# Eight or six buffers in place of two for the scaled chunks of an RMS norm in a transformer layer

### What does this kernel compute?

```python
def rms_norm(x, g):
    xf = x.astype(jnp.float32)
    y = xf * lax.rsqrt(jnp.mean(xf * xf, axis=-1, keepdims=True) + EPS)
    return (y * g.astype(jnp.float32)).astype(x.dtype)

def modulate(h, shift, scale):
    return h * (1.0 + scale) + shift

def trunk_layer(x, mod, lp, k_ctx=None, v_ctx=None):
    sh1, sc1, g1, sh2, sc2, g2, sh3, sc3, g3 = mod
    h = modulate(rms_norm(x, lp['g_ff1']), sh1, sc1)
    x = x + 0.5 * g1 * swiglu(h, lp['w_ff1_in'], lp['w_ff1_out'])
    h = modulate(rms_norm(x, lp['g_mix']), sh2, sc2)
    proj = h @ lp['w_in']
    ...
    x = x + g2 * (merged @ lp['w_out'])
    h = modulate(rms_norm(x, lp['g_ff2']), sh3, sc3)
    x = x + 0.5 * g3 * swiglu(h, lp['w_ff2_in'], lp['w_ff2_out'])
    return x, k, v
```

### What does the change do?

The list of steps stays as it is. The four other norms of the first stage use the eight buffers that norm 0 has; the second and third stage's norms use six buffers in memory that lies behind those eight. Chunk c now waits for the modulation of chunk c-8 or c-6; the first chunks of a norm wait for the norm before it in the same stage to have given back the buffer. The six buffers lie on memory that the value projection of the context tokens uses afterwards, so its copy on ScalarE first waits for the end of the second stage's last norm.

```diff
--- before.py
+++ after.py
@@ -88,7 +88,8 @@
 class Norm:
 
 
-    def __init__(self, i, stage, tile, sq, sc, mo, bufs=2):
+
+    def __init__(self, i, stage, tile, sq, sc, mo, bufs):
         self.i = i
         self.stage = stage
         self.tile = tile
@@ -97,10 +98,10 @@
         self.mo = [mo[c % len(mo)] for c in range(8)]
         self.bufs = bufs
 
-NORMS = [Norm(0, 0, 0, "va", "v", "av", bufs=8), Norm(1, 0, 1, "a", "v", "a")]
-NORMS += [Norm(t, 0, t, "pppppppa", "vvvp", "a") for t in (2, 3, 4)]
-NORMS += [Norm(5 + t, 1, t, "pa", "vvvp", "a") for t in range(5)]
-NORMS += [Norm(10 + t, 2, t, "pa", "v" if t < 2 else "vvvp", "a") for t in range(4)]
+NORMS = [Norm(0, 0, 0, "va", "v", "av", 8), Norm(1, 0, 1, "a", "v", "a", 8)]
+NORMS += [Norm(t, 0, t, "pppppppa", "vvvp", "a", 8) for t in (2, 3, 4)]
+NORMS += [Norm(5 + t, 1, t, "pa", "vvvp", "a", 6) for t in range(5)]
+NORMS += [Norm(10 + t, 2, t, "pa", "v" if t < 2 else "vvvp", "a", 6) for t in range(4)]
 
 def weave(main, total_main, side, total_side):
     m = s = 0.0
@@ -647,7 +648,7 @@
 
         XH = mem(oXH, 8192, F32, "p (c t) -> p c t", c=8)
         RS = mem(oRS, 4096, F32, "p (s t) -> p s t", s=2)
-        TB = {2: mem(oTB, 4096, F32, "p (s t) -> p s t", s=2), 8: mem(oG, 16384, F32, "p (s t) -> p s t", s=8)}
+        TB = {6: mem(oG + 16384, 12288, F32, "p (s t) -> p s t", s=6), 8: mem(oG, 16384, F32, "p (s t) -> p s t", s=8)}
         HB = mem(oF, 4096, BF16, "p (s j t) -> p s j t", s=2, j=2)
         SIL = mem(oF + 4096, 4096, F32, "p (s t) -> p s t", s=2)
 
@@ -811,10 +812,11 @@
 
         def scale_ready(q, i, c):
 
-            if NORMS[i].bufs == 2 and c >= 2:
-                q.wait_ge(*MOD_AT[i, c - 2])
-            elif NORMS[i].bufs == 2 and i >= 2:
-                q.wait_ge(*MOD_AT[i - 1, c + 6])
+            nb = NORMS[i].bufs
+            if c >= nb:
+                q.wait_ge(*MOD_AT[i, c - nb])
+            elif i >= 1 and NORMS[i - 1].stage == NORMS[i].stage:
+                q.wait_ge(*MOD_AT[i - 1, c + (7 - c) // nb * nb])
             q.wait_ge(sig["rstd"], i + 1)
 
         block = es.enter_context(nc.Block())
@@ -1164,6 +1166,7 @@
             def v(half, i):
                 if half == 1:
                     return
+                normed(q, norm_of(1, 4))
                 q.wait_ge(sig["vb"], i - 3)
                 q.wait_ge(st_nv[i % 4], 16 * (i // 4))
                 q.wait_ge(sig["v"], i + 1)
```

### Where does the old version spend its time?

The page is one execution under the profiler, slowest core; times in us unless marked ns, Lnnn a source line. Parts: engine busy times, 40 slices in busy tenths (PEclk is TensorE's granted clock), DMA queues, the critical chain, the costliest instruction groups (busy, mean ns, idle before and its releaser), DMA issues.

```text
span 1634.6 us, 25410 instructions; the slowest of 8 cores (1628.0 to 1634.6 us)
## 1 busy us (share of the span) xinstructions
PE 1486.7 (91%) x8548; PEld 698.3 (43%) x8548; DVE 952.2 (58%) x1678; ACT 493.1 (30%) x739; POOL 158.3 (10%) x235
## 2 busy tenths in 40 slices
PE   1679999999999995698888998999999999999998
PEld 1224555455554442243444444444344444444443
DVE  2256666566666664464556564455376666666666
ACT  1552111111111126755646566144421111111110
POOL 2141000000000012300000000021210000000000
PEclk9889999999999997799999899999999999999999
DMA  9916233444223332357125265474222222222105
GB/s 172 241 31 95 38 67 54 76 78 78 50 55 65 66 91 103 93 126 160 32 59 140 88 152 128 112 181 78 52 40 37 36 37 37 38 38 39 27 1 206
DMA packets 35787, 134.69 MB, mean 82 GB/s; under 512 B 5072, under 2 KB 5200, under 8 KB 33616
## 3 DMA queue, kind: packets, MB, share of 16 engines
q0 software_dynamic: 22560, 79.88, 28.1%
q1 hardware_dynamic: 13104, 53.18, 9.4%
HBM read 191.95 MB, written 20.97 MB: 130 GB/s over the span
## 4 chain that ended last, share of the span: by engine, by line
PE 81%; DMA 5%; ACT 5%; DVE 4%; issue 4%; POOL 1%; DVEq 0%; ACTq 0%; POOLq 0%; SPq 0%
PE ps L838 48%; PE ps L898 18%; DMA arena<-wts 4%; PE ps L1087 3%; PE ps L1076 3%; PE ps L930 2%; PE ps L875 2%; ACT arena L1131 1%; PE ps L1022 1%; PE ps L1045 1%; DMA arena<-xin 1%; DVE arena L1312 1%; DVE arena L1249 1%; POOL arena L1544 1%; DMA arena<-ebias 1%
## 5 line engine op out<-in xcount | busy, mean ns | idle before, releaser
L838 PE MATMUL ps<-arena 128*128 128x512 bf16 (+1 forms) x4096 | 928.2, 375 | 27.7 <-DMA arena<-wts 9.8
L838 PEld LDWEIGHTS ps<-arena 128*128 128x128 bf16 x4096 | 397.3, 99 | 470.5 <-issue 63.6
L1312 DVE SCALAR_TENSOR_TENSOR arena<-ps,arena 128x512 f32<-128x512 f32 (+1 forms) x792 | 515.7, 712 | 7.6 <-PE ps L898 7.1
L898 PE MATMUL ps<-arena 128*128 128x512 bf16 (+1 forms) x1584 | 364.4, 371 | 30.3 <-DVE arena L1312 17.6
L1142 ACT ACTIVATE arena<-ps 128x512 f32<-128x512 f32 (+1 forms) x198 | 113.5, 574 | 814.0 <-PE ps L838 813.9
L1304 DVE TENSOR_TENSOR arena<-arena,ps 128x512 bf16<-128x512 f32 (+1 forms) x198 | 130.1, 657 | 376.8 <-PE ps L838 353.6
L898 PEld LDWEIGHTS ps<-arena 128*128 128x128 bf16 x1584 | 153.6, 98 | 208.1 <-issue 60.0
L1529 POOL DMA_DIRECT2D arena<-wts x150 | 80.1, 540 | 1200.4 <-PE ps L838 880.0
L1131 ACT ACTIVATE arena<-arena 128x512 bf16<-128x512 f32 (+1 forms) x108 | 80.4, 777 | 43.4 <-DVE arena L1249 23.0
L1249 DVE TENSOR_TENSOR arena<-arena 128x512 f32<-128x512 f32 (+1 forms) x92 | 60.8, 682 | 50.6 <-ACT arena L1122 34.8
L1207 ACT ACTIVATE arena<-ps 128x1024 bf16<-128x1024 f32 (+2 forms) x96 | 76.6, 830 | 20.6 <-PE ps L1022 20.5
(11 more groups left out here) (88 smaller groups left out, 685.3 us busy)
## 6 DMA issues: line engine op xcount, KB each, us to landing
arena<-wts POOLq DMA_DIRECT2D x150, 512.0 KB, 7.5
arena<-xin SPq DMA_DIRECT2D x8, 1024.0 KB, 13.7
xspill<-arena SPq DMA_DIRECT2D x4, 2048.0 KB, 6.3
arena<-xspill SPq DMA_DIRECT2D x4, 2048.0 KB, 14.0
yoT<-arena SPq DMA_DIRECT2D x32, 256.0 KB, 2.2
arena<-ebias SPq DMA_DIRECT2D x12, 640.0 KB, 5.6
arena<-ebias SPq DMA_DIRECT2D x8, 768.0 KB, 4.9
nkT<-arena SPq DMA_DIRECT2D x8, 256.0 KB, 3.6
```

What stands on the lines that cost most here:

```text
L838: mm = e.matmul(bank_ap(b)[:, 0:n], lhsT=w[:, kc, cs], rhs=xnview(kc, t), start=kc == 0, stop=kc == 7)
L898: mm = e.matmul(bank_ap(bk)[:, 0:n], lhsT=w[:, jj, m * 128:(m + 1) * 128], rhs=HB[:, HB_TURN[which, b, t] % 2, jj, 0:n], start=jj == 0, st ...
L1312: e.scalar_tensor_tensor(out=xview(m, t), in0=bank_ap(BANK["dn", which, b, t, m])[:, 0:n], scalar=DER[:, 6 * which + 2, m, cond:cond + 1], ...
```

### How fast was the old version?

| | |
|---|---|
| median of 3 runs | 1636.43 us |
| profiled execution, its own time | 1636.12 us |
| span in the profile, slowest core | 1634.6 us |
| spans of the 8 cores | 1628.0 to 1634.6 us |
| mean granted TensorE clock of the cores | 0.964 to 0.971 |
| TensorE matmul (PE) busy | 1486.7 us, 91% |
| VectorE (DVE) busy | 952.2 us, 58% |
| ScalarE (ACT) busy | 493.1 us, 30% |
| GpSimd (POOL) busy | 158.3 us, 10% |

### What was expected?

The prediction took the matrix engine, fed by a scale-modulate-multiply chain, to bound the kernel where the change acts. Gains of 4 and 2.5 us sum to 6.5 of 1636.4 us: 1630 us, 8 times in 10 between 1622 and 1637.

### What happened to the run time?

The edit hardly moved the run time (+0.23%).

The changed kernel takes 1640.71 us (median of 9 runs) against 1636.58 us: a ratio of 1.0023, 95% interval 1.0012 to 1.0033. In three of these eighteen runs one die ran at a lower clock and took longer; the ratios, and the differences in this text, leave such runs out, and the medians without them are 1640.20 and 1636.51 us. The changed kernel is slower by 3.7 us, where 6.5 us less were forecast.

A forecast was written before the change was run, and what follows sets the result against it.

The forecast's parts named there:

- VectorE's waits for modulations vanish: First stage: all 6.6 us of VectorE's waits vanish, 1.6 us a norm; second norm: half of 5.3 us, 2.5 us, comes back.
- The sum of 4 us in the first stage and 2.5 us in the second: Gains counted: 4 us in the first stage, as not every stall is on the path, and 2.5 us in the second norm.
- TensorE's 4.33 us wait at 87 us: First stage: TensorE waits for small VectorE work queued behind the scalings; counted within that stage's 4 us.
- ScalarE can modulate back to back: First norm: with more buffers ScalarE runs without pauses, saving 0.18 us a pair, 0.7 us for the tile's eight chunks.
- Nothing in the third norm: Third norm: the waiting is spread through busy work, so no gain was counted there.
- The new wait ahead of the value copy costs nothing: Ahead of the value projection: the wait is met long before, since the last norm is done during the query projection.
- The strongest way to the other side: GpSimd's early scalings beside VectorE's slow both, about 0.2 us a chunk over some 20 chunks, ending near 1640 us.

### Why was the prediction wrong?

The main cause: more buffers let GpSimd do its scalings, and the squares of the next norm behind them, while VectorE is still scaling, and the two slow each other. VectorE's 92 scalings take 82.7 us in place of 60.8, on the engine whose additions TensorE waits for; TensorE's waits for VectorE rise from 66.9 to 73.0 us (means of the eight cores). With all of the change kept and only GpSimd's old wait put back (below: GpSimd held), the scalings took 62.8 us and the kernel 1632.33 us, about 8 us less than with the whole change and 4.5 less than the kernel before, measured beside it (1636.80).

- *VectorE's waits for modulations vanish, 6.6 us in the first stage and 5.3 us in the second norm.* They did vanish: nothing of them is left in the profile. This is the step that failed all the same, since it took the scalings' own durations for fixed. In the first stage they grew from 21.3 to 28.4 us, 7.1 us more, which takes back the 6.6. In the second norm (600 to 720 us) they grew from 20.6 to 33.8 us. Two buffers were not only a delay: they also held GpSimd back until most of VectorE's scalings were done. Before, 13 of the 92 VectorE scalings ran beside a scaling or a square of GpSimd, after 43.
- *The sum of 4 us in the first stage and 2.5 us in the second.* As the gain of freeing VectorE alone the sum was not far off, 4.5 us with GpSimd held against 6.5 forecast, but its parts were, so that is partly luck: that kernel gained 1.1 us on the kernel before in the first stage's norms, 2.3 in the second's and 2.5 in the mixer behind them (medians of eight cores that scatter by some us). For the change as made the signs are the other way: eight buffers in the first stage alone lost 3.8 us, and what is left over for the second stage, which was not run by itself, is a loss of about 2.
- *TensorE's 4.33 us wait at 87 us is a wait for small VectorE work behind the scalings, part of what was to come back.* Rightly read, but it grew to 6.51 us with the change; with GpSimd held it fell to 2.91 us, and with VectorE's old wait put back in place of GpSimd's it was 8.45 us.
- *ScalarE can modulate back to back, 0.7 us less in the tile without GpSimd.* Right: eight modulations in 5.75 us without a gap. Before, they ran from 60.47 to 67.50 us, so 1.3 us were won, more than counted.
- *Nothing in the third norm.* Wrong: six buffers there alone gained 2.1 us. In that stage VectorE's scalings grew only from 18.9 to 20.5 us. One reason shows in the trace: GpSimd's first scaling falls beside additions with a PSUM operand, which it doesn't slow. After, on core 2, GpSimd's scaling at 1164.60 took 1.27 us and the addition beside it 0.75. Modulations come earlier, and a TensorE wait in this stage is shorter: 3.0 us on every core before, 2.2 on every core with six buffers in this stage alone, and 3.2 with GpSimd held, which gained hardly anything there. That this wait makes the whole gain is not shown. On core 3, before and after, the matmuls behind it:

```profile
1165.51 5.30 PE L838 MATMUL ps<-arena 128*128 128x512 bf16 x16 [3.00 <-ACT arena L1142]
```

```profile
1171.25 3.61 PE L840 MATMUL ps<-arena 128*128 128x512 bf16 x16 [1.28 <-ACT arena L1144]
```

  The wait falls by 1.7 us, and the 16 matmuls by another 1.7. The granted clock in those stretches was 0.68 before and 1.00 after. It is not so on every core: with the whole change the wait is 1.28 us on three cores and 2.19 on five, and on three of the eight, core 2 among them, the matmuls still take 5.30.
- *The new wait ahead of the value copy costs nothing.* Borne out as far as it goes: the wait is still there in the kernel of 1632.33 us.
- *The strongest way to the other side: both engines slowed, 0.2 us a chunk over 20 chunks, near 1640 us.* This is what happened, and about where it ends, but the price was not what was written, so the near hit is luck. As written, 0.2 us over 20 chunks is 4 us; it reaches 1640 only if nothing of the forecast 6.5 us comes back. The count of 20 took in GpSimd's scalings and left out its squares. A VectorE scaling beside GpSimd mostly took 1.1 to 1.75 us where 0.69 is its time alone, and one took 4.20. The mean over all 92 rose by 0.27 us (682 to 949 ns). Against that stood 15.0 us of VectorE's waits that were gone and the third stage's gain. The trace of before already showed the effect in small: where a scaling met GpSimd's, in the second norm, it took up to 1.21 us in place of 0.69.

Part of what the second stage's norms lose, 2.1 us in the median, comes back in the mixer behind them, where the change touches nothing. With buffers added in the first stage alone or in the third alone this is missing (0.0 and 0.2 us), so it belongs to the second stage's norms; how it comes about was not followed up. No run separates what GpSimd's scalings cost from what its squares cost. By the trace after, VectorE's scalings took 13.3 us beyond their time alone beside squares, 8.5 beside scalings and 4.8 beside both; with GpSimd held none ran beside a square, and 7.7 us were left beside scalings. By that the squares, which the forecast did not name, are the larger part.

The Trainium skill describes the mechanism, in "SBUF — State Buffer", section "Who interferes with whom": a VectorE instruction with two SBUF inputs contends with a GpSimd instruction that reads SBUF, one holding the shared port pair while the other stands, and a VectorE instruction with at most one SBUF input does not, unless it runs in a mode that uses both pairs of ports. The trace agrees: the scalings (two SBUF inputs) went from 0.69 to 1.75 us, the additions (PSUM and SBUF) stayed at 0.74. One small instruction with a single SBUF input was slowed too, 0.67 us beside a square after and 0.17 with nothing beside it where GpSimd was held; whether it ran in such a mode no run here shows:

```profile
89.82 0.67 DVE L1295 TENSOR_SCALAR arena<-arena 128x16 f32<-128x16 f32 x1
```

```profile
85.73 0.17 DVE L1302 TENSOR_SCALAR arena<-arena 128x16 f32<-128x16 f32 x1
```

### What carries over to other kernels?

A small ring of buffers may also be what keeps two engines apart. Before widening it, ask which engine starts earlier then, and beside what; a VectorE and a GpSimd instruction that both read two SBUF operands gained little by overlapping here. Try to free the engine on the path and leave the wait on the other: here that alone turned 3.7 us lost into 4.5 us won. It is to be tried stage by stage, since in the third stage the kernel with both engines free was the faster one: there it gained 3.6 us, against 0.5 with GpSimd held back.

### What did the runs show of the hardware?

Two engines that collide do not always take turns. In the first stage VectorE's scaling and GpSimd's square alternated (1.52 and 1.48 us each), but at 663 us a scaling waited 4.20 us through three squares of 1.04 to 1.06 us, none of which was slowed. Just ahead of these squares GpSimd had issued two DMAs, in the first stage none; whether that matters was not tried, and why the turn did not change there is open.
